# Turning gathered token rows with VectorE's block transpose instead of TensorE

## The diff under test

A row is gathered in four pieces of 256 floats, one indirect DMA for each unit of 32 slots: the piece that lands in partition quarter q is quarter q of the row. VectorE then turns all 32x32 blocks with one transpose instruction from xg to xT, which replaces TensorE's eight transposes and ScalarE's copy. Sixteen small matmuls and one VectorE instruction build the table of piece addresses before the first round, and the host orders the gate and up weight rows to suit. In the rest loop the release of the weight buffer moves from TensorE to VectorE.

```diff
-GATHERS = STORES + 16
+GATHERS = UNITS * (STORES + 16)
...
+        rpiece = sb("rpiece", UNITS * NCOL)
...
+            def pieces_picked():
+                pe.wait_ge(tok_ready, 1)
+                for u in range(UNITS):
+                    for q in range(UNITS):
+                        last = mm(pg[q * UNIT:(q + 1) * UNIT, u * NCOL:(u + 1) * NCOL], ident[:, u * UNIT:(u + 1) * UNIT],
+                                  tblt[:, 0:NCOL], start=True, stop=True)
+                last.then_inc(piece_filled, 1)
             for i in range(NT):
+                if i == NT - 1:
+                    pieces_picked()
                 shared_down(i)
...
-            def gathered_turn(t):
-                pe.wait_ge(xg_loaded[t % 2], 16 * (t // 2 + 1))
-                if t >= 1:
-                    pe.wait_ge(xt_ready, t)
-                for c in range(KC):
-                    last = tr(pg[:, c * P:(c + 1) * P], xg[t % 2][:, c:D:KC], ident)
-                last.then_inc(xt_filled, 1)
...
-            def gathered(t):
-                sc.wait_ge(xt_filled, t + 1)
-                if t >= 2:
-                    sc.wait_ge(gu_filled, t - 1)
-                fn(xT[t % 2], slabs(pg[:, :], KC), ACT.Copy).then_inc(xt_ready, 1)
...
-            v.tensor_scalar(tblti[:, 0:NCOL], tbldi[:, 0:NCOL], 3, None, ALU.logical_shift_right).then_inc(tb_ready, 1)
+            link(v.tensor_scalar(tblti[:, 0:NCOL], tbldi[:, 0:NCOL], 3, None, ALU.logical_shift_right))
+            v.tensor_scalar(tblt[:, 0:NCOL], tblti[:, 0:NCOL], float(UNITS), None, ALU.mult).then_inc(tok_ready, 1)
             shared_added(NT - 2)
+            ve.wait_ge(piece_filled, 1)
+            v.tensor_scalar(per(tblx, [[1, UNITS], [UNITS, NCOL]]), slabs(pg[:, 0:UNITS * NCOL], UNITS),
+                            con[:, K_PIECE:K_PIECE + 1], None, ALU.add).then_inc(tb_ready, 1)
...
+            def rows_turned(n):
+                return v.transpose(xT[n].rearrange("p c (u s) -> p c u s", u=UNITS),
+                                   xg[n].rearrange("p (u c s) -> p c u s", u=UNITS, c=KC))
+            def gathered(t):
+                ve.wait_ge(xg_loaded[t % 2], 64 * (t // 2 + 1))
+                if t >= 2:
+                    ve.wait_ge(gu_filled, t - 1)
+                rows_turned(t % 2).then_inc(xt_ready, 1)
+            gathered(0)
+            gathered(1)
             for t in range(NR):
                 hidden(t)
+                if t + 2 <= NR:
+                    gathered(t + 2)
...
+            x2_quarters = d["x2_dram"].rearrange("t (q n) -> (t q) n", q=UNITS)
             def gather(t):
                 if t >= 2:
-                    po.wait_ge(xt_filled, t - 1)
-                g.indirect_dma_start(xg[t % 2], None, d["x2_dram"], bass.IndirectOffsetOnAxis(tblti[:, t:t + 1], 0),
-                                     bounds_check=T - 1, oob_is_err=False).then_inc(xg_loaded[t % 2], 16)
+                    po.wait_ge(xt_ready, t - 1)
+                for u in range(UNITS):
+                    c = t * UNITS + u
+                    g.indirect_dma_start(xg[t % 2][:, u * PW:(u + 1) * PW], None, x2_quarters,
+                                         bass.IndirectOffsetOnAxis(tblx[:, c:c + 1], 0),
+                                         bounds_check=T * UNITS - 1, oob_is_err=False).then_inc(xg_loaded[t % 2], 16)
...
-    arrays["w_e_gate_up"] = np.concatenate([w.reshape(E, P, KC * F) for w in (gate, up)], axis=2)
+    arrays["w_e_gate_up"] = np.concatenate([w.reshape(E, UNITS, KC, UNIT, F).transpose(0, 1, 3, 2, 4).reshape(E, P, KC * F)
+                                            for w in (gate, up)], axis=2)
```

More of the change, by code:

```diff
@@ L111 @@
 K_DST = K_ROOM + 1
-NCONST = K_DST + NT * TOPK
+K_PIECE = K_DST + NT * TOPK
+NCONST = K_PIECE + 1
+PW = D // UNITS
 FILLS = 9
@@ L140, in constants @@
         c[j, K_ROOM] = UNIT * ROOMS[TURN[j]]
+    c[:, K_PIECE] = p // UNIT
     for i in range(NT):
@@ L366, in build @@
         tbldi = rows[:, 6 * F + 2 * P:6 * F + 3 * P].bitcast(I32)
-        tblti = rows[:, 6 * F + 3 * P:6 * F + 4 * P].bitcast(I32)
-        tokcol, dstcol = nbi[:, 4:5], nbi[:, 5:6]
+        tblt = rows[:, 6 * F + 3 * P:6 * F + 4 * P]
+        tblti = rows[:, 6 * F:6 * F + P].bitcast(I32)
+        tblx = rpiece[:, :].bitcast(I32)
+        tokcols, dstcol = nbi[:, 4:4 + UNITS], nbi[:, 3:4]
         pg = ps("pg", 1024)
@@ L518, in build @@
         xg_loaded = [sem(f"rows_gathered{n}") for n in range(2)]
-        xt_filled = sem("gathered_T_in_psum")
+        tok_ready = sem("token_columns_ready")
+        piece_filled = sem("row_pieces_in_psum")
         xt_ready = sem("gathered_T_ready")
@@ L673, in _ @@
             rest_stores = sp.value_load(nbi[0:1, 1:2], min_val=STORES + 16, max_val=STORES + 16 * NREST)
-            rest_gathers = sp.value_load(nbi[0:1, 2:3], min_val=GATHERS + 16, max_val=GATHERS + 16 * NREST)
+            rest_gathers = sp.value_load(nbi[0:1, 2:3], min_val=GATHERS + 64, max_val=GATHERS + 64 * NREST)
             sp.wait_ge(y_filled, NR)
@@ L680, in _ @@
             sp.wait_ge(y_stored[ODD], rest_stores)
-            sp.wait_ge(xg_loaded[1 - ODD], 16 * ((NR + 1) // 2))
+            sp.wait_ge(xg_loaded[1 - ODD], 64 * ((NR + 1) // 2))
             sp.wait_ge(xg_loaded[ODD], rest_gathers)
@@ L1197, in down @@
                 last.then_inc(y_filled, 1)
-            gathered_turn(0)
-            gathered_turn(1)
             for t in range(NR):
@@ L1207, in _ @@
                 hidden_turn(t)
-                if t + 2 <= NR:
-                    gathered_turn(t + 2)
             down(NR - 1)
@@ L1233, in _ @@
                 last.then_inc(y_filled, 1)
[L1234 to L1240, removed]
             for i in range(NT):
@@ L1468, in weighted @@
                 fn(yrow[n], pB[:, :], ACT.Copy).then_inc(y_ready, 1)
-            gathered(0)
-            gathered(1)
             for t in range(NR):
@@ L1476, in _ @@
                 hidden_turned(t)
-                if t + 2 <= NR:
-                    gathered(t + 2)
             weighted(NR - 1)
@@ L1489, in _ @@
                 fn(yrow[ODD], pB[:, :], ACT.Copy).then_inc(y_ready, 1)
-                sc.wait_ge(xt_filled, r + (NR + 2))
-                sc.wait_ge(gu_filled, r + (NR + 1))
-                fn(xT[ODD], slabs(pg[:, :], KC), ACT.Copy).then_inc(xt_ready, 1)
             def gates_spread(i):
@@ L1954, in rest_blocks @@
                 link(v.tensor_scalar(nbi[0:1, 1:2], nbi[0:1, 0:1], 16.0, float(STORES), ALU.mult, ALU.add))
-                link(v.tensor_scalar(nbi[0:1, 2:3], nbi[0:1, 0:1], 16.0, float(GATHERS), ALU.mult, ALU.add))
+                link(v.tensor_scalar(nbi[0:1, 2:3], nbi[0:1, 0:1], 64.0, float(GATHERS), ALU.mult, ALU.add))
             def slot_onehots(x):
@@ L2025, in _ @@
                 v.tensor_tensor(hid[ODD], silu_g[ODD], gu[ODD][:, F:2 * F], ALU.mult).then_inc(h_ready, 1)
-            link(v.memset(bst[:, 0:1], LN_EPS))
+                ve.wait_ge(xg_loaded[ODD], r * 64 + 64 * ((NR - ODD) // 2 + 2))
+                ve.wait_ge(gu_filled, r + (NR + 1))
+                rows_turned(ODD).then_inc(xt_ready, 1)
+                ve.wait_ge(y_filled, r + (NR + 1))
+                v.memset(bst[:, 0:1], LN_EPS).then_inc(rest_free, 1)
+            ve.wait_ge(rest_free, nrest + 1)
             def summed(i):
@@ L2102, in _ @@
             with po.Fori(0, nrest) as r:
[L2103 to L2106, removed]
+                po.wait_ge(xt_ready, r + (NR + 1))
+                chain.link(g.tensor_copy(tokcols, tblx[:, bass.ds(r * UNITS + (NR + 1) * UNITS, UNITS)]))
+                for u in range(UNITS):
+                    g.indirect_dma_start(xg[ODD][:, u * PW:(u + 1) * PW], None, x2_quarters,
+                                         bass.IndirectOffsetOnAxis(tokcols[:, u:u + 1], 0),
+                                         bounds_check=T * UNITS - 1, oob_is_err=False).then_inc(xg_loaded[ODD], 16)
                 po.wait_ge(y_ready, r + (NR + 1))
```

## What the kernel has to compute

```python
def run_block(args):                 # one block of slots, all of expert e
    t_idx, g, e = args
    xb = x_pad[t_idx]                # gathered token rows
    hb = jax.nn.silu(xb @ w_e_gate[e]) * (xb @ w_e_up[e])
    return (hb @ w_e_down[e]).astype(f32) * g[:, None]
routed = jnp.zeros((T + 1, D), f32).at[buf_tok].add(yb.reshape(P, D))[:T]
x = layer_norm(ALPHA * x + routed + shared, ln2_g, ln2_b)
```

## The kernel as it stood

| what | before |
|---|---|
| time, median of 3 (range) | 1727.07 us (1726.5 to 1731.82) |
| span of the profiled execution (its own time) | 1728.6 us |
| TensorE busy / VectorE / ScalarE / GpSimd | 1647.6 / 682.0 / 334.5 / 131.7 us |
| mean granted TensorE clock | 0.988 |
| chain of waits, shares of the span | PE 75%, DMA 15%, DVE 8%, ACT 1% |
| weight queue, whole span | 85,392 packets, 291.69 MB, 42.8% of 16 engines |
| indirect DMA queue, whole span | 13,104 packets, 37.76 MB, 5.6% of 16 engines |
| TensorE waits for expert weights, 960 to 1650 us | 9.6 + 6.3 + 6.0 + 1.8 us |
| a gather in the rounds, issue to landing (median) | 14.7 us |

### Profiler output for the unedited kernel

One profiled execution on the slowest core, in us unless ns is written; L12 is line 12 of the kernel. 1 busy time (PEld: TensorE's weight loads), 2 busy tenths in 40 slices (PEclk: granted clock), 3 DMA queues, 4 the chain that ended last, 5 costly groups with the idle time before them and its releaser, 6 DMA issues.

```text
span 1728.6 us, 23252 instructions
## 1 busy us (share of the span) xinstructions
PE 1647.6 (95%) x9503; PEld 814.6 (47%) x9503; DVE 682.0 (39%) x1083; ACT 334.5 (19%) x546; POOL 131.7 (8%) x139
## 2 busy tenths in 40 slices
PE   6999999999999999999999999999999989989967
PEld 3444455666666555555554554433333333323323
DVE  5010126888888865553434776200000000000008
ACT  1111112222222221111000220112212112112113
POOL 0000000000000000000001113211111111111110
PEclk9999999999999999999999999999999999989989
DMA  6114101111111001114115008699999999999858
GB/s 228 49 49 155 64 13 42 33 37 36 36 36 36 25 13 49 49 49 146 61 37 201 25 25 352 259 424 422 424 423 422 423 423 417 420 401 418 355 212 359
DMA packets 98578, 330.60 MB, mean 191 GB/s; under 512 B 8097, under 2 KB 58433, under 8 KB 80321
## 3 DMA queue, kind: packets, MB, share of 16 engines
q1 hardware_dynamic: 85392, 291.69, 42.8%
q0 software_dynamic: 13104, 37.76, 5.6%
HBM read 306.36 MB, written 33.03 MB: 196 GB/s over the span
## 4 chain that ended last, share of the span: by engine, by line
PE 75%; DMA 15%; DVE 8%; ACT 1%; issue 1%; SPq 0%; DVEq 0%; POOL 0%; POOLq 0%; ACTq 0%
PE pA L1169 13%; PE pg L732 11%; PE pg L760 11%; PE pB L1195 5%; DMA rEF<-w_e_gate_up 4%; DMA rCD<-w_e_gate_up 4%; PE pg L773 2%; PE pB L1032 2%; PE pA L1032 2%; PE pX L972 2%; DMA rA<-y_dram 2%; DMA ew<-w_e_gate_up 2%; PE pg L972 2%; DMA rB<-w_e_gate_up 2%; PE pA L926 2%; PE pB L926 1%
## 5 line engine op out<-in xcount | busy, mean ns | idle before, releaser
L760 PE MATMUL pg<-rA,hw 128*128 128x384 f32 x768 | 264.5, 493 | 0.7 <-ACT aTr L1306 0.7
L2018 DVE TENSOR_TENSOR rows<-rows,pA 128x256 f32<-128x256 f32 x44 | 18.6, 422 | 525.9 <-ACT rows L1454 525.9
L1169 PE MATMUL pA<-rCD,aTr 128*32 128x512 f32 (+2 forms) x720 | 213.7, 599 | 5.8 <-DMA rCD<-w_e_gate_up 3.9
L732 PE MATMUL pg<-rEF,rA 128*128 128x512 f32 x448 | 196.1, 600 | 5.2 <-ACT rCD L1285 3.1
L760 PEld LDWEIGHTS pg<-rA,hw 128*128 128x128 f32 x768 | 140.2, 190 | 86.5 <-ACT aTr L1306 0.9
L732 PEld LDWEIGHTS pg<-rEF,rA 128*128 128x128 f32 x448 | 85.8, 193 | 112.1 <-issue 109.7
L1169 PE MATMUL pA<-rB,aTr 128*32 128x512 f32 (+1 forms) x448 | 116.9, 610 | 13.7 <-DMA rEF<-w_e_gate_up 7.4
L1169 PE MATMUL pA<-rA,aTr 128*32 128x512 f32 (+1 forms) x336 | 114.8, 605 | 0.0
L1169 PE MATMUL pA<-ew,aTr 128*32 128x512 f32 (+1 forms) x272 | 109.7, 619 | 4.3 <-DMA rEF<-w_e_gate_up 2.2
L1195 PE MATMUL pB<-rCD,rows 128*32 128x512 f32 (+2 forms) x360 | 108.8, 595 | 0.0
L1169 PE MATMUL pA<-rEF,aTr 128*32 128x512 f32 (+1 forms) x384 | 108.5, 601 | 0.0
(11 more groups left out here) (403 smaller groups left out, 2406.2 us busy)
## 6 DMA issues: line engine op xcount, KB each, us to landing
rCD<-w_e_gate_up SPq DMA_DIRECT2D x21, 2048.0 KB, 31.3
rA<-w_e_gate_up SPq DMA_DIRECT2D x11, 2048.0 KB, 30.4
rB<-w_e_gate_up SPq DMA_DIRECT2D x11, 2048.0 KB, 28.6
ew<-w_e_gate_up SPq DMA_DIRECT2D x11, 2048.0 KB, 29.8
rEF<-w_e_gate_up SPq DMA_DIRECT2D x11, 2048.0 KB, 28.6
rCD<-w_e_down SPq DMA_DIRECT2D x21, 1024.0 KB, 31.4
hw<-w_in SPq DMA_DIRECT2D x36, 512.0 KB, 4.0
rA<-w_e_down SPq DMA_DIRECT2D x11, 1024.0 KB, 30.4
```

Of the source, the lines that this page charges most:

```text
L732: last = mm(big_bank(fill), x1T[:, c, i * P:(i + 1) * P], strip[n % 2][:, c, :], start=(c == 0), stop=(c == KC - 1))
L760: last = mm(pg[:, n * 512:n * 512 + HALF], hw3[m][:, c, :], x1T[:, c, n * HALF:(n + 1) * HALF], start=(c == 0), stop=(c == KC - 1))
L1169: last = mm(gu[n][o:o + w, :], xT[n][:, c, o:o + w], at(gate_up_home(j % NB)[0], gate_up_home(j % NB)[1] + c * F, [[2 * D, 2], [1, F]]), s ...
L2018: v.tensor_tensor(hid[n], silu_g[n], gu[n][:, F:2 * F], ALU.mult).then_inc(h_ready, 1)
```

## A guess before measuring

The prediction took DMA transfers to bound the 44 expert rounds, with TensorE close behind. Its terms, -4 (TensorE) + 13 (transfers) + 5 (start), summed to +14 us, so 1741 us, likely between 1718 and 1775.

## Timing with the edit

New time over old: 1.0085, so slower.

The kernel with the change takes 1744.12 us (median of 4 runs, 1743.16 to 1745.05) against 1728.32 us before: ratio of the runs 1.0085, 95% interval 1.007 to 1.010, so 15 to 16 us slower.

A forecast was written before the change was run, and what follows sets the result against it.

The forecast's parts named there:

- 5 us at the start: Before the first round: picking the pieces, four issues of 1 us and VectorE's turn in a row, also delaying the first refill.
- main premise: In the 44 expert rounds, DMA share near 1.01 at some 420 GB/s: transfers set the stage's end.
- TensorE's 40 us are worth next to nothing: Expert rounds: eight transposes a round removed, 44 x 0.90 = 40 us, but TensorE then waits for weights instead.
- The 4 us credited after the last weight wait: Rounds after the last weight wait: of TensorE's 40 us removed, only about 4 us shorten the kernel.
- 9 to 17 us of transfers: Expert rounds: 13,824 more packets at 11 to 20 ns, over 16 engines, lengthen transfers; +13 us in the sum.
- Gathers that fall behind: Expert rounds: small packets alternating with large weight packets may delay gathers and stall rounds now and then; no size given.

## Looking back

### Why the prediction was right, and where its steps were off

The forecast was 1741 us (1718 to 1775), from -4 us for the rounds after the last weight wait, +13 us of transfers and +5 us at the start. Measured: 1744.12 us, 15.8 above 1728.32. The traces give 0, +8.4 and +7.1 us for the three terms, so their errors of +4, -4.6 and +2.1 us mostly cancel: that the sum came so near is partly luck, while its main premise, that transfers set the end of the rounds, held.

- **The main cause.** In the expert rounds the DMA engines are busy almost without a gap (share 0.97 to 1.01 from 1110 to 1610 us, before and after), so the end of the rounds is the time of the transfers plus the time at which they begin, and both grew: 8.4 us more packet time for the same 240 MB, and the first refill of a weight buffer 4.1 us later. With whole rows gathered and VectorE's turn kept, the kernel took 1729.58 us, ratio 1.0002 (0.9992 to 1.0011) to the kernel before; with the four 1 KB pieces put into the kernel before and TensorE's turn kept, 1747.25 us beside 1728.83. The turn is worth nothing in either direction; the pieces are the loss.
- **TensorE's 40 us are worth next to nothing: held.** Its waits for weights rose from 23.7 to 60.5 us. When 18.3 MB of gathers were left out of the changed kernel, its span fell from 1742.1 to 1684.8 us, with the DMA share still 1.01: what shortens this stage is fewer or faster transfers.
- **The 4 us credited after the last weight wait: failed.** The step took the last wait to lie four rounds from the end, as the chain of waits shows it (it ended at 1598.67 us), and to stay there. But the kernel before already waited 0.4 us for weights ahead of its last fixed round, until 1634.50 us, so time saved in the rounds before it would be waited out there unless the loads landed sooner, and they landed later: in the changed kernel TensorE waited 5.4 us until 1610.57 us and 1.5 us until 1647.13 us, again ahead of the last fixed round. There was nothing left to credit.
- **9 to 17 us of transfers: 8.4 us measured, and another mechanism.** The step said that 13,824 more packets would each cost 11 to 20 ns. The indirect queue has only 2,208 more packets in the trace, because four pieces travel in one packet: besides 4,096 bytes its sizes are 3,076, 2,056, 1,036 and 16 bytes, as if each skipped piece of the four counted 4 bytes, and so read the packets hold exactly 18,432 pieces, four for each of the 4,608 rows. The packets of 4,096 bytes, scattered rows among them, took 163 ns in the mean instead of 160.5. What grew most is the weights' own packets: 313 to 321 ns for 8 KB, 618 to 624 ns for 16 KB. Of the 8.4 us (586.8 instead of 578.4 us of 16 engines' time for the same 240 MB) the weights make 5.9, the rows 1.2 and packets of a few bytes 1.3. In the changed kernel an 8 KB weight packet took 322 ns with a row packet starting within 1 us of it and 314 ns without; before, it was 313 and 316. With three DMAs added to each whole-row gather that move no row, the weight packets stayed at 313 and 619 ns; so the pieces' data slow them, not the mere number of DMAs. Whether it is the 1 KB or that four DMAs carry data at once was not separated, and through what the packets meet is open.
- The Trainium skill, on the page "DMA: Bandwidth & Descriptors", section "Why small descriptors are slow (HBM only)", tells of a fixed overhead of each packet that is spread by putting descriptors together, worth it only for descriptors of 256 bytes or less. The trace agrees in that pieces of 1 KB came four to a packet and lengthened packets of 4,096 bytes by 3 ns in the mean.
- **5 us at the start: a term missing.** The piece table, the four issues (1.0 us each) and VectorE's turn (1.25 us) stood ahead of the first round's up product. It began 1.5 us later although this execution had been 3.1 us ahead, so they cost 4.5 us, as the step said. But TensorE then stood idle for 6.9 us, and the granted clock over 1090 to 1110 us fell to 0.83, a mix of the two levels 1.2 and 2.4 GHz, where it had been 1.00 before; that first product took 9.62 us instead of 7.04. These 2.6 us were not in the sum. They count because the first refill of a weight buffer waits for that product. In the kernel before with three empty DMAs added to each gather, that refill left 4.6 us late, and the kernel took 10.4 us longer (1738.62 us).
- **Gathers that fall behind: present, but free.** VectorE waited for gathers 13.8 us in the rounds, in 11 waits. From the third round on each turn was done at least 10 us before the up product that uses it began, so none of these waits held up TensorE.
- Three microseconds of the difference of the two profiled spans come from elsewhere: near 660 us, in a part of the program that was not changed, a weight load landed 1.4 us earlier in the changed kernel's execution, and the matmuls behind it ran 1.7 us faster. In the traces of all seven kernels the work that waits for this load began between 664.8 and 666.8 us.

### What to carry to other kernels

Where the DMA share stands at 1 through a stage, take compute off the engines only if it takes no transfer time in return: here 40 us of TensorE work bought nothing, and cutting the gathers into 1 KB pieces made the transfers of the stage take 1.5% longer (586.8 instead of 578.4 us). Read the duration of a packet of the queue that was not touched, before and after, since a share of 1.01 looks the same at 423 and at 416 GB/s. And look at what a later start of a transfer-bound stage delays: here each microsecond before the first refill came back as about one at the end of the 240 MB.

### What the hardware showed unexpectedly

Gathering 32 rows of 4 KB into 32 partitions at a time, four DMAs a round, slowed the packets of the rounds in the mean, its own (160 to 190 ns for 4 KB) and those of the weights (313 to 377 and 618 to 733 ns), and took the kernel from 1728.83 to 1827.31 us. An 8 KB weight packet with no row packet starting within 1 us of it still took 315 ns. The same bytes in four DMAs of 128 partitions each cost 18.4 us, about a fifth of that. The Trainium skill, page "SBUF — State Buffer", section "Door 1: The DMA port swizzle", says that the bandwidth of a transfer depends on how many of the memory's 16 ports its partitions reach; by its formula the first 32 partitions reach eight. The run fits that in direction, but shows durations only, no ports.

VectorE's block transpose of 128x1024 floats, through a strided view, took 1.24 us on average, a little more than the 0.90 us of TensorE's eight transposes, and GpSimd's four issues a round took 1.0 us each; from the third round on neither delayed TensorE.
